# Which engine makes the low parts of two early weight pieces: halves on GpSimd and VectorE, or wholes on VectorE

**Trace summary.** The page is one execution under the profiler, slowest core; times in us unless marked ns, Lnnn a source line. Parts: engine busy times, 40 slices in busy tenths (PEclk is TensorE's granted clock), DMA queues, the critical chain, the costliest instruction groups (busy, mean ns, idle before and its releaser), DMA issues.

```text
span 333.5 us, 5088 instructions; the slowest of 8 cores (328.6 to 333.5 us)
## 1 busy us (share of the span) xinstructions
PE 307.3 (92%) x1980; PEld 266.1 (80%) x1980; DVE 226.1 (68%) x320; ACT 194.5 (58%) x265; POOL 155.5 (47%) x129
## 2 busy tenths in 40 slices
PE   8799999786998898999999999999999979899991
PEld 8667899686877887898898898898897869687781
DVE  1755798799485737845735567555459589778985
ACT  3735766852848666457646755646463654765443
POOL 2100990348575667336326506614632498087700
PEclk9999999997999999999999999999999999999999
DMA  7999999916578499961961773574553869773911
GB/s 119 315 374 321 332 305 336 322 35 232 157 257 284 143 256 294 290 202 78 255 236 59 241 241 105 205 237 160 204 172 101 284 224 230 268 243 141 295 81 63
DMA packets 11896, 72.51 MB, mean 217 GB/s; under 512 B 1600, under 2 KB 1856, under 8 KB 3808
## 3 DMA queue, kind: packets, MB, share of 16 engines
q1 hardware_dynamic: 11872, 72.18, 67.6%
HBM read 71.65 MB, written 0.52 MB: 216 GB/s over the span
## 4 chain that ended last, share of the span: by engine, by line
PE 64%; DVE 16%; ACT 7%; issue 5%; DMA 4%; POOL 3%; SPq 0%; DVEq 0%; ACTq 0%
PE psW L261 8%; PE psW L263 7%; PE psW L262 7%; PE psT L1442 6%; PE psW L1518 3%; POOL wlo L602 3%; DVE wlo L602 3%; ACT whi L735 3%; PE psT L1660 3%; DMA wraw<-in_stream 2%; PE psS L1716 2%; DMA xa<-in_xk 2%; PE psS L1715 2%; PE psS L1714 2%; PE psS L1717 2%
## 5 line engine op out<-in xcount | busy, mean ns | idle before, releaser
L602 POOL TENSOR_TENSOR wlo<-wraw,whi 128x512 fp32r<-128x512 f32 x88 | 122.4, 1423 | 122.8 <-ACT whi L735 122.8
L735 ACT ACTIVATE whi<-wraw 128x2048 fp32r<-128x2048 f32 x41 | 78.2, 1915 | 10.6 <-DMA wraw<-in_stream 8.0
L602 DVE TENSOR_TENSOR wlo<-wraw,whi 128x2048 fp32r<-128x2048 f32 (+1 forms) x20 | 49.5, 2479 | 23.3 <-ACT whi L735 23.3
L1019 DVE TENSOR_TENSOR ptL<-psT,ptH 128x512 fp32r<-128x512 f32 (+1 forms) x48 | 27.2, 594 | 21.3 <-ACT ptH L735 21.3
L261 PE MATMUL psW<-whi,hTH 128*128 128x512 f32 (+1 forms) x88 | 35.0, 398 | 4.5 <-POOL wlo L602 3.4
L735 ACT ACTIVATE ptH<-psT 128x512 fp32r<-128x512 f32 (+1 forms) x48 | 23.5, 526 | 20.4 <-PE psT L1442 20.4
L263 PE MATMUL psW<-whi,hTL 128*128 128x512 f32 (+1 forms) x88 | 33.6, 381 | 0.0
L262 PE MATMUL psW<-wlo,hTH 128*128 128x512 f32 (+1 forms) x88 | 33.5, 380 | 0.0
L1260 DVE TENSOR_REDUCE nmax<-psS 128x1 f32<-128x1280 f32 x16 | 23.8, 1489 | 12.8 <-PE psS L1717 12.7
L915 ACT ACTIVATE E<-psS,nmax 128x1280 f32<-128x1280 f32 x16 | 21.3, 1333 | 11.7 <-DVE nmax L1260 11.7
L1442 PE MATMUL psT<-ident,E 128*128 128x128 f32 x160 | 22.7, 273 | 1.6 <-DVE ptL L1019 1.6
(11 more groups left out here) (231 smaller groups left out, 758.6 us busy)
## 6 DMA issues: line engine op xcount, KB each, us to landing
wraw<-in_stream SPq DMA_DIRECT2D x58, 1024.0 KB, 7.5
xs<-in_xk SPq DMA_DIRECT2D x4, 1024.0 KB, 26.5
row<-in_rows SPq DMA_DIRECT2D x6, 256.0 KB, 8.5
xa<-in_xk SPq DMA_DIRECT2D x2, 512.0 KB, 11.6
wv<-in_wv SPq DMA_DIRECT2D x1, 1024.0 KB, 11.0
wkv<-in_wkv SPq DMA_DIRECT2D x1, 768.0 KB, 14.8
gate<-in_gate_b SPq DMA_DIRECT2D x1, 512.0 KB, 11.5
xo<-in_xk SPq DMA_DIRECT2D x1, 512.0 KB, 8.0
```

What stands on the lines that cost most here:

```text
L602: last = engine.tensor_tensor(lo(p)[:, cols], raw(p)[:, cols], hi(p)[:, cols].bitcast(F32), ALU.subtract)
L735: return nc.scalar.activation(out, x, ACT.Copy, scale=scale)
L1019: return tt(out, x, h.bitcast(F32), ALU.subtract)
```

**Old kernel.**

| what | value |
|---|---|
| median of 3 runs | 336.54 us (335.16 to 337.64) |
| profiled execution, its own time | 335.26 us |
| its span, slowest core | 333.5 us (328.6 to 333.5 over the cores) |
| TensorE / VectorE / ScalarE / GpSimd busy | 307.3 / 226.1 / 194.5 / 155.5 us (92 / 68 / 58 / 47%) |
| chain that ended last, by engine | PE 64%, DVE 16%, ACT 7%, issue 5%, DMA 4%, POOL 3% |
| low parts on GpSimd (L602, 88 slices of 128x512) | 122.4 us, 1423 ns each |
| low parts on VectorE (L602, 20 of them) | 49.5 us, 2479 ns each |
| VectorE's half of u 0's low part | starts at 69.67 us, takes 2.30 us |
| stretch 60 to 82 us: VectorE / TensorE / GpSimd busy | 19.96 / 16.47 / 11.36 us of 22.00 |

**Reference program.**

```python
h = rms_norm(x, norm_g) * (1 + scale) + shift
ux, gpx, qax, kvax, gmx, mpx, mmx = split_in(h @ w_in)
q = (rms_norm(qax, q_norm_g) @ w_qb)                  # queries, 16 heads
pool_x = pool_mix(ux, w_pool, pool_scale)             # 4 channel groups, windows 2/4/8/16
attn_x = block_attention(...)                         # all latent and context keys
x = x + gate * ((sigmoid(mx) * ((pool_x * silu(gpx)) @ w_proj_pool)
                 + sigmoid(mm) * ((attn_x * silu(gmx)) @ w_proj_mla)) @ w_out)
```

**Patch.** VectorE makes the whole low parts of the two pieces, each in one instruction of 128x2048, at the places in its order where it made its halves. GpSimd's four slices, the two semaphores of VectorE's halves and TensorE's two waits on them are gone; TensorE waits once for each piece, before its first tile.

```diff
-POOL_LOW = {("qa", 0), ("u", 0), ("u", 1), ("u", 2)}
+POOL_LOW = {("u", 1), ("u", 2)}
...
-        qa_low = sem("qa_low")
-        u0_low = sem("u0_low")
...
@@ GpSimd
-            low_part(nc.gpsimd, ("qa", 0), 2, 0, PW // 2).then_inc(lo_pool, 1)
-            low_part(nc.gpsimd, ("u", 0), 2, 0, PW // 2).then_inc(lo_pool, 1)
             settle = Settled(pool, kr_step)
...
@@ VectorE
             own_tokens(3)
-            low_part(nc.vector, ("qa", 0), 1, PW // 2, PW).then_inc(qa_low, 1)
+            low(("qa", 0))
             turned_x(2 * t)
             turned_x(2 * t + 1)
...
             sub_hi(hTL[:], hT[:], hTH[:]).then_inc(hTL_rdy, 1)
-            low_part(nc.vector, ("u", 0), 1, PW // 2, PW).then_inc(u0_low, 1)
+            low(("u", 0))
             gained_window(1, 0)
...
@@ TensorE, u 0 and then qa
                 for kt in tiles:
-                    if g == 0 and kt == KT // 2:
-                        pe.wait_ge(u0_low, 1)
...
             for kt in range(KT):
-                if kt == KT // 2:
-                    pe.wait_ge(qa_low, 1)
```

**Predicted.** VectorE was taken to set the pace around the change, with TensorE full behind it. Freeing 1.1 + 0.6 = 1.6 us there, 1.0 to 1.6 reaching the end, took 336.54 to 335.2 us, range 333.8 to 336.9.

**Effect.** The edit saved 0.69% of the run time.

| | before | changed |
|---|---|---|
| median of 7 runs | 335.19 us (334.80 to 337.64) | 333.60 us (332.69 to 334.22) |
| ratio, 95% interval | | 0.9931 (0.9903 to 0.9960) |
| span of the profiled execution, slowest core | 333.5 us | 331.8 us |
| mean span of the 8 cores | 331.1 us | 329.2 us |
| VectorE / GpSimd busy | 226.1 / 155.5 us | 223.7 / 149.6 us |

The changed kernel is faster by 0.7%, 2.3 us by the ratio (1.3 to 3.3), 1.6 us by the two medians. The means of the same runs, 335.73 and 333.43 us, lie 2.3 us apart like the ratio. VectorE was given two half pieces more to make and was busy for less time than before.

What follows compares the result with a forecast made beforehand.

Steps and rivals of the forecast that it cites:

- A half piece beside GpSimd costs as much as a whole one alone: VectorE's low parts: 128x1024 beside GpSimd's slices takes 2.32 us, 128x2048 with GpSimd idle 2.29, so added halves cost nothing.
- The second pair of scalings falls from 1.67 to 0.60, the split of hT from 1.77 to about 1.2: VectorE's hT work near GpSimd's slices: time freed once GpSimd is quiet, 1.1 us and 0.6 us.
- The sum, 1.1 + 0.6 = 1.6 us in VectorE's stretch: VectorE between 62 and 72 us: scalings and split of hT together take 1.6 us less.
- TensorE does not wait for the larger low parts: TensorE's first product of u: it follows a later VectorE step, so whole low parts add no wait.
- 1.0 to 1.6 us of it reach the end: From VectorE through kv, qn and qnT to TensorE, full behind them: 1.0 to 1.6 us of the saving reaches the end.
- The way to the other side: VectorE's stretch: scalings slow without GpSimd, whole pieces 0.5 us dearer each, hT split gives 0.5 back; 337.0 us, no chance given.
- 335.2 us, 336.54 less 1.3, with 333.8 as the low end: Whole kernel: forecast time 0.4% under the earlier 336.54 us, range 333.8 to 336.9; within 1% had chance 0.89.

**Why the prediction had the mechanism right and the time outside its range.**

The main cause of the measured outcome: where GpSimd's subtractions and VectorE's met, one waited until the other's instruction was done, so GpSimd's share of the low parts cost VectorE more than it saved it. Without GpSimd's four slices, and with nothing put in their place, VectorE's half pieces took 1.22 us instead of 2.3 and its stretch, from the second pair of scalings of hT to the turned query, fell from 17.43 to 13.82 us. The change, with whole pieces on VectorE, takes 15.75 us there: it spends 1.93 us of these 3.6 on the two extra halves and keeps 1.68 us. With GpSimd subtracting again beside VectorE's whole pieces, the kernel took 336.29 us (ratio 1.0028 to before) and the gain was gone.

The Trainium skill, page "SBUF — State Buffer", section "Who interferes with whom", says that VectorE and GpSimd share a port pair, that this pair is an exclusive lock, that a VectorE instruction with two SBUF inputs contends with a GpSimd one that reads SBUF, and that the order of issue decides who blocks. The trace agrees: VectorE's instructions grew by 1.1 us, most of a GpSimd slice's 1.28, or by what was left of a slice, and an instruction with one input in PSUM kept its time beside a slice: `kv`, 0.42 us at 67.64 us in the kernel before, with a slice running from 67.37.

Point by point:

- *A half piece beside GpSimd costs as much as a whole one alone, so the added halves are free.* Right: 2.32 and 2.30 us for the halves, 2.28 and 2.28 for the wholes.
- *The second pair of scalings falls from 1.67 to 0.60, the split of hT from 1.77 to about 1.2.* Right: 0.60 and 1.22.
- *The sum, 1.1 + 0.6 = 1.6 us in VectorE's stretch.* Right: 1.68 us up to the first head with TensorE's clock held in both kernels by small products in its waits, 1.59 without, as means of eight cores.
- *TensorE does not wait for the larger low parts.* Right: none of its waits in the stretch ends on a low part. Before, the first product of u waited 0.68 us for VectorE's `kv`; after, it starts at 72.33 us, behind a `kv` step that started at 71.77, and the low part had been done at 70.41.
- *1.0 to 1.6 us of it reach the end, and 1.3 is taken off.* The 1.3 was too small. The medians of seven runs are 1.59 us apart, the means and the ratio say 2.3 (1.3 to 3.3), and the pair with filled waits lies 1.57 us apart by the means. Behind this stretch nothing took the gain back: from the first head's maximum to the last one's it was 177.1 us before and 176.5 after, as means of eight cores.
- *The way to the other side, with the slow scalings due to something else and whole pieces 0.5 us dearer.* It did not happen. It needed GpSimd not to be the cause.
- *335.2 us, 336.54 less 1.3, with 333.8 as the low end.* This is the step that failed, by both of its terms. The level of 336.54 us was the median of three runs, of which one had been 337.64. Seven runs of the same kernel have a median of 335.19 and a mean of 335.73, and 25 more in later rounds a mean of 335.68, so the level was 0.8 to 1.35 us too high. The profiled execution, at 335.26 us, had already shown it. The gain was 0.3 (medians) to 1.0 us (means) larger than the 1.3. Neither alone takes the time out of the range: 336.54 less 2.3 is 334.2, and 335.19 less 1.3 is 333.9. Both together gave 333.60, 0.2 us below it. That 335.19 less the sum of 1.6 comes out at 333.6 exactly is luck, as median and mean of those seven runs differ by half a microsecond.
- *No term for TensorE's clock.* The prediction does not mention it. Filling TensorE's waits, which held its granted clock at 1.00, took 1.0 us off the kernel before and 0.3 off the changed one, as means of all runs. In one profiled execution of each, the clock cost both the same within 0.1 us up to the first head. Whether a term of up to 0.7 us belongs in the sum is open.

What stays open besides: the interval of the ratio reaches to 3.3 us, and the stages behind the first head were half a microsecond shorter after in one profiled execution of each, which no run isolates. Contention is shown to cause 1.6 to 1.7 us of the gain; the cause of what there may be beyond that is not shown.

**What to carry to other kernels.**

Splitting one tensor between VectorE and GpSimd gained nothing here, where both read two SBUF operands: look for a VectorE instruction whose time per column doubles beside a GpSimd one, and price the split by what its neighbours lose too. By these traces GpSimd's work is best placed where VectorE is idle, waiting, or reading PSUM; no run here moved it there. When a gain below 1% is forecast, three runs that spread over 2.5 us don't fix the level: let the range carry the spread of the level and that of the gain together.

**What the runs showed of the hardware that was not expected.**

- The two engines took turns by instruction. Where both had work queued, the one that waited went next: slice, split of hT, slice, u piece in the run with GpSimd subtracting again, and a second slice there that took up to 3.32 us because VectorE's whole piece of 2.28 went ahead of it. GpSimd's own view of the low parts before shows the same, one of four slices at 2.27 us:

```profile
L602 POOL TENSOR_TENSOR wlo<-wraw,whi x4: 1284/1296/2266, 62.3 to 68.6; 128x512 fp32r<-128x512 f32 x4
```

- The second scaling of hT reads one SBUF tensor beside two values per partition, and it was held all the same: the pair took 1.67 us instead of 0.60.
- So who is first decides who pays. In the kernel before, GpSimd's first slice was ahead of a scaling and the pair took 1.67 us; in the run with GpSimd subtracting again it came a little later, and the pair stayed at 0.60.
- TensorE's granted clock fell to the 1.2 GHz level for a while on all eight cores of the kernel before within 56 to 100 us, around waits of 2.3, 1.0 and 1.5 us on the slowest core, and on four of eight in the changed one, whose first wait is 1.2 us. Where it fell on the products of the query they took 8.76 instead of 7.41 us. The waits alone don't tell on which core it falls. With GpSimd subtracting again, core 3 had waits of 2.29, 1.59, 1.02 and 1.54 us and a mean clock of 1.00 in that stretch; without GpSimd's slices, core 7 had waits of 0.16, 0.40 and 1.54 us and 0.96. The Trainium skill, page "TensorE: Matmul & The Clock Gate", section "What's actually happening", has these two levels and says that the clock follows how busy TensorE has lately been. The runs agree: with small products in the three waits all eight cores stayed at 1.00 in that stretch, which was worth about 0.7 us up to the first head in either kernel.
